# Row sums of the token rows moved from GpSimd to ScalarE in a trunk kernel's first stretch, and the first weight split moved ahead of the copies

**Profile.** How to read it: one execution, slowest core, us unless ns; L and a number is a source line. 1 busy time by engine, 2 the same in 40 slices (tenths; PEclk the granted TensorE clock), 3 DMA queues, 4 the chain that set the end, 5 groups by cost and what they waited for, 6 DMA issues and landing times.

```text
span 2724.8 us, 51772 instructions
## 1 busy us (share of the span) xinstructions
PE 2625.7 (96%) x20485; PEld 2464.1 (90%) x20485; DVE 1251.2 (46%) x2012; ACT 872.4 (32%) x1531; POOL 431.2 (16%) x617
## 2 busy tenths in 40 slices
PE   7999999999888999999999999999989989999998
PEld 6999999977444899999999999989979979999998
DVE  6444325555544254442254442277645565444423
ACT  2222224133433242222242222244344444322221
POOL 3000003000343010000020000065335542000001
PEclk9999999999999899999999999999989999999998
DMA  4223322322899223233222333223210124323331
GB/s 116 88 85 89 103 79 71 78 72 63 292 340 324 71 70 90 87 96 96 63 78 85 91 97 91 69 68 85 78 37 1 32 67 113 93 85 91 99 87 42
DMA packets 397752, 262.99 MB, mean 97 GB/s; under 512 B 10984, under 2 KB 370613, under 8 KB 397608
## 3 DMA queue, kind: packets, MB, share of 16 engines
q1 hardware_dynamic: 386096, 223.03, 28.0%
q0 software_dynamic: 11536, 38.28, 4.2%
HBM read 251.71 MB, written 9.56 MB: 96 GB/s over the span
## 4 chain that ended last, share of the span: by engine, by line
PE 90%; DVE 4%; issue 2%; ACT 1%; POOL 1%; DMA 1%; SPq 0%; DVEq 0%; POOLq 0%; ACTq 0%
PE ps L496 68%; PE ps L482 5%; PE ps L2318 2%; PE ps L1431 1%; PE ps L1443 1%; PE ps L2334 1%; PE ps L1483 1%; PE ps L510 1%; PE ps L1374 1%; PE ps L1392 1%; PE ps L539 1%; PE ps L1375 1%; PE ps L2342 1%; POOL xT L1025 1%; DVE hd_lo L999 1%
## 5 line engine op out<-in xcount | busy, mean ns | idle before, releaser
L474 DVE TENSOR_TENSOR w_lo<-w_raw,w_hi 128x1024 fp32r<-128x1024 f32 (+1 forms) x314 | 421.8, 1343 | 964.8 <-ACT w_hi L467 963.1
L496 PE MATMUL ps<-hd_hi,w_hi 128*128 128x272 f32 x3712 | 775.8, 291 | 4.0 <-DVE w_lo L474 3.9
L496 PE MATMUL ps<-hd_lo,w_hi 128*128 128x272 f32 x3712 | 768.6, 288 | 0.0
L496 PE MATMUL ps<-hd_hi,w_lo 128*128 128x272 f32 x3712 | 764.5, 287 | 0.0
L467 ACT CAST w_hi<-w_raw 128x1024 fp32r<-128x1024 f32 (+1 forms) x314 | 350.8, 1117 | 1101.7 <-PE ps L496 1027.7
L496 PEld LDWEIGHTS ps<-hd_hi,w_hi 128*128 128x128 f32 x3712 | 581.9, 189 | 13.1 <-issue 12.7
L496 PEld LDWEIGHTS ps<-hd_lo,w_hi 128*128 128x128 f32 x3712 | 585.3, 189 | 0.0
L496 PEld LDWEIGHTS ps<-hd_hi,w_lo 128*128 128x128 f32 x3712 | 582.8, 189 | 0.0
L1025 POOL TENSOR_TENSOR xT<-xT,rstd_rows 128x272 f32<-128x272 f32 x96 | 84.5, 909 | 1686.9 <-DVE rstd_rows L1050 1686.9
L496 PE MATMUL ps<-h_hi,w_hi 128*128 128x272 f32 x1232 | 255.6, 289 | 0.0
L496 PE MATMUL ps<-h_lo,w_hi 128*128 128x272 f32 x1232 | 254.9, 288 | 0.0
(11 more groups left out here) (522 smaller groups left out, 3082.1 us busy)
## 6 DMA issues: line engine op xcount, KB each, us to landing
w_raw<-in_ffn_w_gate_dram SPq DMA_DIRECT2D x88, 512.0 KB, 3.9
w_raw<-in_ffn_w_up_dram SPq DMA_DIRECT2D x88, 512.0 KB, 3.8
w_raw<-in_ffn_w_down_dram SPq DMA_DIRECT2D x64, 704.0 KB, 4.6
k_pages<-in_cache_a_k_dram SPq DMA_DIRECT2D x128, 256.0 KB, 4.6
v_pages<-in_cache_a_v_dram POOLq DMA_DIRECT2D x128, 256.0 KB, 4.5
w_raw<-in_c_w_in_dram SPq DMA_DIRECT2D x33, 512.0 KB, 4.1
w_raw<-in_ab_w_in_dram SPq DMA_DIRECT2D x25, 512.0 KB, 4.0
w_raw<-in_ab_w_out_dram SPq DMA_DIRECT2D x8, 512.0 KB, 3.7
```

The source lines that it names most:

```text
L474: e.tensor_tensor(w_lo[:, n % 2, 0:nk * P], raw[:, n % RAW, 0:nk * P], w_hi[:, n % 2, 0:nk * P].bitcast(F32), ALU.subtract).then_inc(sem(" ...
L496: mm = e.matmul(ps[:, bank + h, 0:TH], w, x[:, k0 + k, half(h)], start=first and k == 0 and w is wh and x is x_hi, stop=last and k == nk - ...
```

**Starting point.**

| what | us |
|---|---|
| time, median of three runs | 2729.63 |
| the profiled execution: its own time / its span | 2726.71 / 2724.8 |
| TensorE, VectorE, ScalarE, GpSimd busy | 2625.7, 1251.2, 872.4, 431.2 |
| the token rows and gains are in | 10.46 |
| GpSimd squares and sums the rows | 10.46 to 32.04 |
| ScalarE rounds the first weight unit | 11.77 to 12.81 |
| TensorE turns the rows, eight steps about 1.29 apart | 10.64 to 21.40 |
| VectorE copies one step: prompt columns, sample columns | 0.69, 0.18 |
| ScalarE makes one `hd_hi` on its own | 0.52 |
| ScalarE loads a table of functions | 1.28 |
| VectorE reduces the partial sums (L963) | 1.48, from 37.53 |
| VectorE goes on to the end of `row_diag` | 39.04 to 42.30 |

**Task.**

```python
def rmsnorm(x, g):
    xf = x.astype(jnp.float32)
    y = xf * lax.rsqrt(jnp.mean(xf * xf, axis=-1, keepdims=True) + NORM_EPS)
    return (y * g.astype(jnp.float32)).astype(x.dtype)

def swiglu(x, w_gate, w_up, w_down):
    return (jax.nn.silu(x @ w_gate) * (x @ w_up)) @ w_down

hdn = rmsnorm(x, gains[0])
x = x + 0.5 * rmsnorm(swiglu(hdn, ffn_w_gate[layer, 0], ffn_w_up[layer, 0], ffn_w_down[layer, 0]), gains[1])
...
```

**Change tried.** ScalarE squares each block of token rows and adds the squares up in the same instruction, where GpSimd multiplied and added in three instructions a block. Two blocks are done before the first high halves of the tokens wait for the gains, one before the first weight unit is rounded, and the last two before the second unit is rounded. VectorE no longer reduces partial sums. It takes the low half of weight unit 0 after the first copy, and the low half of step k - 2 after the copy of step k.

```diff
-            e.wait_ge(sem("gpsimd_stage"), nth["row_sums_ready"])
-            chain(e, e.tensor_reduce(mean, row_parts[:, :, :], AX.X, ALU.add))
+            e.wait_ge(sem("scalar_stage"), nth["row_sums"])
             chain(e, e.tensor_scalar(mean, mean, 1.0 / D_MODEL, EPS, ALU.mult, ALU.add))
...
-            mark(e, "pool_small", e.memset(row_parts[:, PT, :], 0.0))
-            e.wait_ge(sem("rows_in"), 48)
-            for c in range(PT + 1):
-                n = P if c < PT else NS
-                rows_c = rows_p[:, c, :] if c < PT else rows_s[:, :]
-                sq = row_squares[0:n, c % 2, :]
-                mark(e, "pool_small", e.tensor_tensor(sq, rows_c, rows_c, ALU.mult))
-                mark(e, "pool_small", e.tensor_tensor(sq[:, 0:512], sq[:, 0:512], sq[:, 512:1024], ALU.add))
-                ins = e.tensor_tensor(row_parts[0:n, c, :], sq[:, 0:256], sq[:, 256:512], ALU.add)
-            ins.then_inc(sem("gpsimd_stage"), reached("row_sums_ready"))
+            e.memset(row_small[:, 2, PT:PT + 1], 0.0).then_inc(sem("gpsimd_stage"), reached("row_sums_zero"))
...
         @block.scalar
         def _(e):
+            def rows_squared(c):
+                n, rows_c = (P, rows_p[:, c, :]) if c < PT else (NS, rows_s[:, :])
+                return e.activation(row_squares[0:n, c, :], rows_c, ACT.Square, accum_out=row_small[0:n, 2, c:c + 1])
+
+            e.wait_ge(sem("rows_in"), 48)
+            rows_squared(0)
             act_split(e, 0, 0, KD)
+            rows_squared(1)
+            rows_squared(2)
             e.wait_ge(sem("vector_stage"), nth["gains_ready"])
             act_pre(e, 0, 0, 0, KD)
+            rows_squared(3)
+            e.wait_ge(sem("gpsimd_stage"), nth["row_sums_zero"])
+            rows_squared(PT).then_inc(sem("scalar_stage"), reached("row_sums"))
             act_split(e, 1, 0, KD)
             act_pre(e, 0, 1, 0, KD)
...
                 e.tensor_copy(xT[:, k, SEQ:T], ps[:, 2 * (k % 3) + 1, 0:NS]).then_inc(sem("x_ready"), 1)
-            dve_split(e, 0, 0, KD)
-            for k in range(KD):
+                if k == 0:
+                    dve_split(e, 0, 0, KD)
+                if k >= 2:
+                    x_low(e, 0, *pre_of(0), 0, k - 2)
+            for k in range(KD - 2, KD):
                 x_low(e, 0, *pre_of(0), 0, k)
             dve_split(e, 1, 0, KD)
```

More of the change, by code:

```diff
@@ L64 @@
     "scalar": (
-        (),
+        (
+            "row_sums",
+        ),
         (
@@ L87 @@
         (
-            "ident_zero", "ones_ready", "ident_ready", "row_sums_ready",
+            "ident_zero", "ones_ready", "ident_ready", "row_sums_zero",
         ),
@@ L340, in build @@
         at_row = at_h + (PT + 2) * D_MODEL * 4
[L341 to L344, removed]
+        row_squares, _ = place("row_squares", [P, PT + 1, D_MODEL], F32, at=at_row)
+        row_diag, _ = place("row_diag", [P, T], F32, at=at_row + 5 * D_MODEL * 4)
+        row_small, _ = place("row_small", [P, 3, 8], F32, at=at_row + 6 * D_MODEL * 4)
         ps = stack.enter_context(nc.psum_tensor("ps", [P, 8, 512], F32))
```

**Forecast.** The prediction took VectorE to bound the opening; unit 1 starting 6.7 us earlier plus some 0.3 us from products quickening sooner made 7 us, giving 2722.6 us, range 2719 to 2727.

**Outcome.** New time over old: 0.9973, so close to no change.

The changed kernel took 2724.72 us against 2732.06 us for the kernel before, medians of 20 runs each (2719.46 to 2730.03, and 2725.89 to 2736.78). The ratio is 0.9973 with a 95% interval of 0.9967 to 0.998: faster by 0.27%, or 7.3 us. The profiled execution took 2721.52 us, with a span of 2719.9 us. Of all runs on these pages one stands apart, an execution of 6500.07 us among the ten with GpSimd's old work put back, and it is left out of that median.

The account below looks back on a forecast made before the run.

Parts of the forecast that it names:

- TensorE stumbles behind the low halves, and the change frees VectorE: Opening: TensorE's first product, at 25.82 us, trails VectorE's low halves; the change silences GpSimd and fills VectorE's gaps.
- Before, TensorE takes up unit 1 when the low half of that unit ends, at 34.3 us: Opening of the kernel before: TensorE starts weight unit 1 when its low half ends, at 34.3 us, then never pauses.
- The four gain scalings fall from 2.77 to about 0.7 us, and copies start near 12.1: VectorE, before the copies: scalings shrink from 2.77 to about 0.7 us, so copies start near 12.1, not 14.06.
- VectorE is then the bound, and TensorE starts at 22.5 once copies and five low halves are done: Opening: one copy (0.9), split (1.2), seven copies (6.3), five low halves (2.1) end at 22.5; TensorE starts 3.3 us earlier.
- Two squarings of 1.2 us and a rounding end at 26.5, the low half of unit 1 at 27.7: ScalarE, after its eighth high half at 23.0: squarings and unit 1's rounding end at 26.5; VectorE's low half adds 1.2.
- TensorE's unit 0 ends at 27.9, and unit 1 starts at about 27.7 instead of 34.4, 6.7 us earlier: TensorE: eight steps of 0.68 us at the slow pace end unit 0 at 27.9; unit 1's earlier start gains 6.7 us.
- Some 0.3 us more if the products quicken before unit 1: TensorE's products in the opening: some 0.3 us more gained if they quicken before unit 1, not inside it.
- The dropped reduce is off the path: VectorE's removed reduce of row sums (1.48 us) gains nothing, since TensorE was full there; sums are ready long before `row_diag`.
- What unit 1's start gains stays to the end: After the opening: TensorE never pauses from unit 1 on, so the 6.7 us gained at its start lasts.
- The way to a slower end, extra table loads for Square and Copy and slower accumulating squares: ScalarE: five extra 1.28 us loads and slower squares push unit 1's low half past 34.3; about 2732 us; slower 0.03.

**Why the prediction was right.**

The forecast was 2722.6 us, 7 us under the kernel before, likelier within 0.3% of it than beyond. Measured were 2724.72 against 2732.06 us: 7.3 us, 0.27%. The mechanism was right; some steps on the way to the number were not.

In what follows a low half is the difference that VectorE makes from a value and its rounded high half, of tokens (`hd_lo`, 128x272) or of a weight unit (`w_lo`, 128x1024); weight units are counted from 0. TensorE first turns the token rows in eight steps, VectorE copies each step out of PSUM, and then the products begin, 0.227 us apart (the slow pace) until TensorE's clock rises, 0.125 us after. The opening ends at a mark, the start of ScalarE's rounding of the third weight unit, which TensorE's last product with unit 0 releases: 41.23 us before, 33.52 us after, 7.71 us earlier.

**The main cause is that GpSimd's row sums no longer keep VectorE waiting.** Eight low halves of tokens took 9.63 us beside the row sums and take 0.49 us each without them. With the changed kernel whole and GpSimd's fifteen multiplications and additions run beside it for nothing, 6.5 of the 7.71 us that the opening had gained were lost again. With GpSimd filling tiles instead, which only writes, 1.1 us were lost. With the row sums moved alone and VectorE's order left as it was, the opening gained 5.8 us; with the order alone, 0.9 us, most of it TensorE's clock.

The Trainium skill, page SBUF — State Buffer, section Who interferes with whom, says that a VectorE instruction with two SBUF inputs contends with a GpSimd instruction that reads SBUF, not with one that only writes it. The runs agree: 1.27 us on average for a low half of the tokens beside multiplications and additions, 0.494 us beside fills. The section SBUF: two separate sides of the same page of the Trainium skill adds that whichever of the two starts first holds the shared ports for the whole instruction while the other blocks. The traces agree: a low half ended 0.3 us after the end of a GpSimd instruction, whether that one took 0.8 or 2.9 us, and a GpSimd addition that started inside a low half took 2.13 us instead of 1.28. By the section Who interferes with whom of the Trainium skill `tensor_scalar` may enter a mode that uses both pairs of ports; no run here shows the mode, only that the scalings of 8 columns took 0.613 us each beside fills and 0.172 us alone.

Step by step:

- *TensorE stumbles behind the low halves, and the change frees VectorE.* Right. TensorE's first product came at 25.82 us before and at 22.12 after, 3.70 us earlier; weight unit 1 began at 34.61 and 27.23, 7.38 us earlier. The other 3.68 us are pauses behind low halves that went away and, for about 0.4, the clock.
- *Before, TensorE takes up unit 1 when the low half of that unit ends, at 34.3 us.* Misread. That low half ended at 34.30, but unit 0's last product started at 34.38 and unit 1 followed 0.23 us behind it, at 34.61, without a wait. The end of unit 0 set it in both kernels.
- *The four gain scalings fall from 2.77 to about 0.7 us, and copies start near 12.1.* They took 0.79 us, and the first copy started at 12.31, with the rows 0.2 us later than before.
- *VectorE is then the bound, and TensorE starts at 22.5 once copies and five low halves are done* (the terms add up to 22.6). This step failed, though the time was near. A copy (0.69 and 0.18 us) was put at 0.9 us and a low half at 0.42, together 1.32 us a step, just over the 1.29 us in which TensorE turns one. But neighbouring instructions overlap: with GpSimd filling tiles, where VectorE did not wait, a copy and a low half took 1.11 us from start to start. From the fifth copy on VectorE kept TensorE's pace (17.37, 18.65, 19.94, 21.23), so the bound was TensorE's turning, and the first product waited for the last copy, which ended at 22.01. That the wrong bound gave nearly the right time is luck: 1.32 and 1.29 us lie close together.
- *Two squarings of 1.2 us and a rounding end at 26.5, the low half of unit 1 at 27.7.* A squaring took 1.04 us and its accumulator's read 0.19, start to start again 1.04. The rounding ended at 25.59, the low half at 26.85.
- *TensorE's unit 0 ends at 27.9, and unit 1 starts at about 27.7 instead of 34.4, 6.7 us earlier.* Unit 1 can't start before unit 0 ends, and before the change it started at 34.61. Both times were 0.2 us too early, so the difference was not touched: 34.61 - 27.9 is 6.7 too. Measured were 27.23 and 7.38 us, since TensorE began 0.4 us sooner than forecast and quickened inside unit 0.
- *Some 0.3 us more if the products quicken before unit 1.* They did, at 26.7 us, where in the kernel before they quickened inside unit 1, at about 35.3. From unit 1's start to the mark the difference grew from 7.38 to 7.71 us, by 0.33.
- *The dropped reduce is off the path.* Right: the row sums were ready at 24.65 us and VectorE came to them at 30.07, and the low half of the third weight unit waited for ScalarE's rounding, not for the chain of `row_diag`.
- *What unit 1's start gains stays to the end.* Right in the main: 7.7 us at 57 us, 7.26 at 974, and 7.3 in the medians.
- *The way to a slower end, extra table loads for Square and Copy and slower accumulating squares.* It did not happen: the changed kernel has the same two loads in the opening, at 0.97 and at 28.92 us, 1.28 us each, and a squaring (1.04 to 1.06 us) took about as long as a rounding of as many columns (1.03 to 1.05).

From TensorE's start on the forecast times came 0.4 to 0.9 us late: durations were added up where the distance between starts was wanted, and the squaring was put at 1.2 us.

**What to carry to other kernels.**

Before laying work of VectorE beside work of GpSimd, look at what each reads: an instruction with two SBUF inputs next to GpSimd instructions that read SBUF moved at one per GpSimd instruction here, while copies from PSUM kept their 0.69 us. Moving sums off GpSimd paid not because they were late, but because of what they did to a neighbour on the path. Add up a chain on one engine by the distance between starts, and check whether the engine that feeds it isn't the slower one by then. And when two openings are compared by a mark, count the products at the slow pace in each before a few tenths of a us are put down to the change: of the 0.9 us that the order alone gave, 0.7 were these.

**What the runs showed of the hardware.**

- Beside GpSimd's multiplications and additions a low half of 128x272 took up to 2.12 us against 0.49, and the block was mutual: an addition of GpSimd of 1.28 us took 2.13. A low half of 128x1024 (1.23 us alone) ended 1.08 us after the GpSimd instruction that it had started in, in the kernel before and with GpSimd's old work put back alike.
- Four scalings of 8 columns took 2.77 us beside GpSimd's sums, 2.56 beside its fills and 0.79 without either. VectorE's scalings have one input and were held up by fills too, where low halves were not.
- ScalarE squares 128x1024 and sums each row in 1.04 us and a read of 0.19, where GpSimd needed three instructions, 3.9 us a block. ScalarE's roundings beside GpSimd's work kept their 1.03 us.
- The granted clock stands at 1.00 in the windows of the opening, yet the first products came 0.227 us apart for 272 columns, 1.2 columns a ns, the lower of the two levels (1.2 and 2.4 GHz). They quickened to 0.125 us, 2.2 columns a ns, the higher level, 4.6 us after the first product in the changed kernel, 3.7 to 5.8 us after it in the four experiments, and 9.6 us after it in the kernel before, where TensorE paused behind low halves. For a first stretch the distance of the products has to be read, not that column.
